# When a mixture-of-experts stage asks for its weights: behind the first row gather, an overflow block at the end, and the next layer's weights at the last split

## The edit

Three things change on SyncE's queue. The weights behind block 0's up-projections wait for the first gather of rows (`xg0`) instead of `o_ps` and `lg_ps`. The loop over overflow blocks and experts does one turn less, and the last overflow block is moved behind the last expert; VectorE's tables of row numbers, places and slot weights take the same order. And the next layer's projection weights are asked for when the last slab is split (`e_lo`), no longer when the last block's output is in SBUF (`y_sb`).

```diff
                 if l > 0:
-                    sp.wait_ge(S("y_sb"), at("y_sb", l - 1, expert_blocks(W(l - 1))))
+                    sp.wait_ge(S("e_lo"), 3 * expert_blocks(W(l - 1)))
...
                 sp.wait_ge(S("w_lo"), at("w_lo", l, SPLITS))
                 up(own(0))
-                sp.wait_ge(S("o_ps"), at("o_ps", l, tiles(l)))
+                sp.wait_ge(S("xg0"), at("xg0", l, 16))
                 up(own(1))
                 down(own(0))
-                sp.wait_ge(S("lg_ps"), at("lg_ps", l, tiles(l)))
                 for e in range(2, LEAD):
                     up(own(e))
                     down(own(e - 1))
 
                 sp.wait_ge(S("route"), at("route", l, 8))
                 n0 = issued[0]
-                with sp.Fori(0, more) as i:
+                with sp.Fori(0, more - 1) as i:
...
-                issued[0] += 6 * more
-                for e in range(LEAD + more, NE):
+                issued[0] += 6 * (more - 1)
+                for e in range(LEAD + more - 1, NE):
                     up(own(e))
                     down(own(e - 1))
+                e = bass.ds(sp.value_load(eid_i[0:1, more - 1:more], min_val=0, max_val=NE - 1), 1)
+                live = sp.value_load(live_i[0:1, more - 1:more], min_val=0, max_val=1)
+                up(e, live=live)
                 down(own(NE - 1))
+                down(e, live=live)
...
                 turns = [(slice(0, LEAD), slice(0, LEAD)),
-                         (slice(LEAD + 1, LEAD + 2 * more, 2), slice(LEAD, LEAD + more)),
-                         (slice(LEAD + 2 * more, nb), slice(LEAD + more, NE))]
-                more_turns = slice(LEAD, LEAD + 2 * more - 1, 2)
+                         (slice(LEAD + 1, LEAD + 2 * more - 2, 2), slice(LEAD, LEAD + more - 1)),
+                         (slice(LEAD + 2 * more - 2, nb - 1), slice(LEAD + more - 1, NE))]
+                more_turns = [(slice(LEAD, LEAD + 2 * more - 3, 2), slice(0, more - 1)), (slice(nb - 1, nb), slice(more - 1, more))]
...
-                    ts(tab_i[:, more_turns], psb(3)[:, 128:128 + more], float(YROWS), None, ALU.add)
-                    ts(dst_i[:, more_turns], psb(3)[:, 128 + more:128 + 2 * more], float(2 * YROWS), None, ALU.add)
-                    slot_weights(more_turns, 128 + 2 * more, more).then_inc(S("route"), 1)
+                    for b_, o_ in more_turns:
+                        ts(tab_i[:, b_], psb(3)[:, 128 + o_.start:128 + o_.stop], float(YROWS), None, ALU.add)
+                        ts(dst_i[:, b_], psb(3)[:, 128 + more + o_.start:128 + more + o_.stop], float(2 * YROWS), None, ALU.add)
+                        last = slot_weights(b_, 128 + 2 * more + o_.start, more)
+                    last.then_inc(S("route"), 1)
```

## The program it belongs to

```python
D_MODEL = 1024; N_EXPERTS = 16; TOP_K = 2; EXPERT_FF = 256

def grouped_moe(h, router_w, router_b, w1, w3, w2):
    s = jax.nn.sigmoid(jnp.einsum('bld,de->ble', h, router_w))
    ...                                     # the best group of 4 experts, its best two: idx
    w = jnp.take_along_axis(s, idx, axis=-1)
    w = w / jnp.sum(w, axis=-1, keepdims=True)
    combine = jnp.sum(jax.nn.one_hot(idx, N_EXPERTS) * w[..., None], axis=-2)
    y = jnp.zeros_like(h)
    for e in range(N_EXPERTS):
        a = jax.nn.silu(h @ w1[e]) * (h @ w3[e])
        y = y + combine[..., e:e + 1] * (a @ w2[e])
    return y

for i in range(DEPTH):
    ...
    x = x + m[:, 2] * mix                                     # mix ends in the product with w_o
    h2 = modulate(rms_norm(x, norm2_g[i]), m[:, 3], m[:, 4])
    x = x + m[:, 5] * grouped_moe(h2, ...)                    # the context stream likewise in layer 0
```

## Baseline

| | before |
|---|---|
| median of 3 runs | 2212.28 us (2208.6 to 2217.06) |
| profiled execution: its time, its span | 2215.46 us, 2213.7 us |
| TensorE (PE) busy | 2065.2 us, 93% of the span |
| weight loads into TensorE (PEld) | 1678.9 us, 76% |
| VectorE (DVE) busy | 1371.7 us, 62% |
| ScalarE (ACT) busy | 981.5 us, 44% |
| GpSimd (POOL) busy | 351.8 us, 16% |
| chain that ended last | PE 82%, DVE 7%, DMA 5%, ACT 4% |
| DMA | 316.47 MB, mean 143 GB/s |

### Profiler output for the unedited kernel

The page is one execution under the profiler, slowest core; times in us unless marked ns, Lnnn a source line. Parts: engine busy times, 40 slices in busy tenths (PEclk is TensorE's granted clock), DMA queues, the critical chain, the costliest instruction groups (busy, mean ns, idle before and its releaser), DMA issues.

```text
span 2213.7 us, 27782 instructions
## 1 busy us (share of the span) xinstructions
PE 2065.2 (93%) x10423; PEld 1678.9 (76%) x10423; DVE 1371.7 (62%) x1529; ACT 981.5 (44%) x1302; POOL 351.8 (16%) x377
## 2 busy tenths in 40 slices
PE   5879999999999999999999687999999999989994
PEld 2646788888888888878888564668888878878883
DVE  2656566666656643579999665553334454679996
ACT  3745511411121122338888565442422223448883
POOL 3200000000000000104555312000000000015562
PEclk7979999999999999999999887999999999999997
DMA  8020044534456531459756631102433433476595
GB/s 293 1 53 15 20 129 145 146 104 137 128 171 186 149 115 53 143 211 325 288 200 209 210 147 48 29 1 81 110 81 98 107 90 119 146 269 223 188 347 204
DMA packets 222886, 316.47 MB, mean 143 GB/s; under 512 B 20832, under 2 KB 162368, under 8 KB 221376
## 3 DMA queue, kind: packets, MB, share of 16 engines
q1 hardware_dynamic: 198272, 264.09, 37.5%
q0 software_dynamic: 19328, 32.08, 4.3%
q10 hardware_dynamic: 5184, 18.88, 2.2%
HBM read 353.69 MB, written 36.78 MB: 176 GB/s over the span
## 4 chain that ended last, share of the span: by engine, by line
PE 82%; DVE 7%; DMA 5%; ACT 4%; issue 2%; SPq 1%; ACTq 0%; POOL 0%; POOLq 0%; DVEq 0%
PE ps L696 37%; PE ps L686 27%; PE ps L924 4%; DMA MGZ<-in_mod_w 2%; PE ps L1169 2%; PE ps L883 1%; PE ps L775 1%; PE ps L872 1%; DVE WS L1895 1%; PE ps L908 1%; PE ps L909 1%; PE ps L910 1%; DMA MGZ<-y_rows 1%; PE ps L709 1%; DMA BR<-h_rows,tab_i 1%
## 5 line engine op out<-in xcount | busy, mean ns | idle before, releaser
L696 PE MATMUL ps<-HTH,WS 128*128 128x512 f32 (+1 forms) x2496 | 679.5, 356 | 6.8 <-DVE WS L1895 6.7
L696 PEld LDWEIGHTS ps<-HTH,WS 128*128 128x128 f32 x2496 | 444.5, 189 | 80.9 <-DVE WS L1895 10.1
L696 PE MATMUL ps<-HTL,WS 128*128 128x512 f32 (+1 forms) x1248 | 442.0, 354 | 0.0
L1417 ACT ACTIVATE WS<-RAWB 128x1536 fp32r<-128x1536 f32 (+1 forms) x122 | 156.6, 1283 | 333.8 <-PE ps L696 213.0
L686 PE MATMUL ps<-HTH,MGH 128*128 128x512 f32 x1024 | 283.3, 400 | 5.3 <-DVE MGH L2341 4.0
L1895 DVE TENSOR_TENSOR WS<-RAWB,WS 128x1536 fp32r<-128x1536 f32 (+1 forms) x122 | 183.2, 1502 | 147.5 <-ACT WS L1417 147.2
L696 PEld LDWEIGHTS ps<-HTL,WS 128*128 128x128 f32 x1248 | 236.1, 189 | 33.6 <-issue 1.2
L686 PE MATMUL ps<-HTL,MGH 128*128 128x512 f32 x896 | 259.4, 396 | 0.0
L686 PEld LDWEIGHTS ps<-HTH,MGH 128*128 128x128 f32 x1024 | 191.1, 191 | 45.2 <-DVE MGH L2341 4.3
L696 PE MATMUL ps<-BRH,WS 128*128 128x512 f32 (+1 forms) x768 | 213.3, 354 | 0.0
L1614 ACT ACTIVATE HTH<-RING 128x2048 fp32r<-128x2048 f32 x100 | 190.8, 1910 | 13.3 <-PE ps L686 13.3
(11 more groups left out here) (339 smaller groups left out, 3065.0 us busy)
## 6 DMA issues: line engine op xcount, KB each, us to landing
RING<-in_moe_w SPq DMA_DIRECT2D x300, 512.0 KB
RAWB<-in_w_in SPq DMA_DIRECT2D x112, 512.0 KB, 4.2
MGZ<-in_mod_w SPq DMA_DIRECT2D x80, 512.0 KB, 4.0
RAWB<-in_w_branch SPq DMA_DIRECT2D x64, 256.0 KB, 4.6
MGZ<-y_rows SPq DMA_DIRECT2D x20, 512.0 KB, 6.6
RAWB<-in_w_o SPq DMA_DIRECT2D x16, 512.0 KB, 3.5
HTF<-in_mod_w SPq DMA_DIRECT2D x6, 1024.0 KB
h_rows<-BR ACTq DMA_DIRECT2D x10, 512.0 KB, 10.0
```

What stands on the lines that cost most here:

```text
L696: last = mm(psb(pair)[:, c0:c1], a[:, k0 + k, :], b[:, k, c0:c1], start=(k == 0 and i == 0), stop=(k == kn - 1 and i == 2))
L1417: act_f(parts(s, words(s))[0], raw_slab(r, words(s)), ACT.Copy).then_inc(S("w_hi"), 1)
```

## A guess before measuring

TensorE was taken to bound the expert stage, but DMAs the chain where the change acts. Savings of 8.6 + 5.5 - 2, about 12 us, gave 2200 us, range 2191 to 2213.

## On the chip

Run time went down by 0.59%.

The changed kernel takes 2199.05 us (median of 6 runs, 2197.88 to 2202.03) against 2212.8 us for the kernel before (6 runs beside it): a ratio of 0.9941, 95% interval 0.9928 to 0.9954, or 13.8 us less. The profiled execution has a span of 2199.9 us against 2213.7 us. TensorE is busy for as long as before, 2064.1 us against 2065.2 us; what went is time in which it stood still.

The account below looks back on a forecast made before the run.

Parts of the forecast that it names:

- The gathers: First gather of each layer's expert stage: about 3.2 us instead of 7.5, 4.3 us saved per layer, 8.6 in all.
- The price: Expert stages: four or five slabs now come after the gather, block 1's first after about 5 us; 2 us charged for waits.
- The strongest way to the other side: Saturated overflow stretch: slab lead was needed, TensorE waits 12 us in each layer against 14 saved, 2222 us; slower 0.09.
- Between the layers: Layer 0's last scatter, 7.59 us: empty last block moves no rows and projection weights are asked for earlier, 4.5 us saved.
- The end: Layer 1's end, last scatter with the probably empty block last: 1 us more saved.

## Review

### Why the prediction was right, and which of its steps missed

The prediction was 2200 us, 12 us saved; 2199.05 us and 13.8 us were measured. The places were right: the time came from DMAs on which TensorE waited at the head of each expert stage and between the layers. Holding the weights back until the first gather has landed takes away TensorE's waits for the two gathers, 2.3 us in layer 0 and 4.5 us in layer 1; with the hold taken out of the changed kernel again those waits are back (2.7 and 4.5 us) and the ratio goes from 0.9941 (0.9928 to 0.9954) to 0.9972 (0.9959 to 0.9984). Asking for the next layer's projection weights earlier, with an overflow block last, takes 5.4 us from the passage between the layers and 1.3 us from the end. By cuts at the same places in each trace these parts make 12.5 us of the 13.8. Several of the steps came out otherwise than the prediction had them.

**The gathers.** The step said: 7.5 us each, 3.2 us with idle DMA engines, 4.3 us saved in each layer. They took 4.42 and 4.50 us, only 3 us less. The 3.2 us were taken from layer 1's last scatter, as a transfer of the same size. It is not one: it moves 0.21 MB, and the first two gathers of layer 1 move 0.59 MB together. But the size makes little of it, since with the earlier request alone the scatter of a full block (0.52 MB in the kernel before) took 3.33 us. The kernel before had the better measure, its third gather, which moves 0.29 MB with no other queue at work and takes 4.3 us. The DMA view of the kernel before, at that gather (989.7 to 994.2 us) and at the scatter (2187.44 to 2190.64 us), shows the queue's packets, MB and share of 16 engines, and then the transfer with its us to landing:

```profile
q0 software_dynamic: 144, 0.29, 24.6%
...
BR<-h_rows,idx_i POOLq DMA_INDIRECT x1, 4.3
...
q0 software_dynamic: 144, 0.21, 17.7%
...
y_rows<-MGZ,put_i POOLq DMA_INDIRECT x1, 3.2
```

So the second gather, issued 1.4 us behind the first, is hardly what keeps the first at 4.4 us. What the shorter gathers were worth shows where little is given back for them: in the changed kernel with block 1's up weights asked for early, the expert stage of layer 0 is 3.5 us shorter than before (263.0 to 259.5 us) and that of layer 1 is 4.8 us shorter (235.1 to 230.3 us), 8.3 us against the 8.6 us that the prediction had put on the two gathers. So the size was near and the reason only half right. A transfer's duration is not what the engine behind it loses: in layer 0 TensorE waited for 2.3 us of the 7.55, since it still had routing products to do, and with the wait gone its transposes start 5.3 us after the gather's issue (984.61 - 979.28). Another part came from the clock. The kernel before, layer 0: its chain right behind the gather, and then a stretch of TensorE (the granted clock is the third figure from the end):

```profile
986.85 1.79 PE ps L1169 x8
988.64 2.77 PE ps L709 x16
...
988.00:992.00 4.00, 4.00 (x24) 3.87 (x23) 2.20 (x3) 1.02 (x1) 1.23 (x2) 0.67 0.15 25
```

After its wait TensorE was granted the lower of its two levels (1.2 GHz) for a part of this stretch, 0.67 in the mean, and the eight transposes took 1.79 us. Without the wait they take 0.90 us and the sixteen products that keep it busy 1.81 us instead of 2.77: 1.9 us more. Of these 4.2 us 3.2 are left when block 1's products begin, 17.6 instead of 20.9 us after the gather's issue, because TensorE then waits for the rounding of the gathered rows.

The Trainium skill, "DMA: Bandwidth & Descriptors", section "Anatomy of one DMA — SWDGE (gpsimd) path", gives about 2.0 us fixed and the bytes over 436 GB/s; for the 0.29 MB of that lone gather this makes an estimate of 2.7 us. The trace agrees for the fixed part, since a last scatter whose block moves no rows takes 2.08 us; for the gather it does not, and the measured 4.3 us decides.

**What the prediction's sum did not have.** In layer 1 the gather is also issued earlier, 17.5 us after the w_o product instead of 19.0 us. There it had waited for the store of the normalised rows, which the same weights slowed. The kernel before, from its chain:

```profile
1939.25 12.23 DMA h_rows<-BR
```

In the changed kernel the stores of both layers take a median of 5.3 us against 10.0 us, and the chain goes through the routing instead: 1.4 us that the sum did not hold. All three profiled kernels in which weights wait for the gather show 17.5 us here, and all those without that wait 18.9 to 19.2 us.

**The price.** Charged were 2 us, with block 1's first slab there 5 us after the gather. It landed 8.4 us after it in layer 0 and 7.4 us after it in layer 1. Until it landed the engines moved about 2.4 MB (985.7 to 993.7 us, at 248, then 283, then 410 GB/s), more than twice that slab of 1 MB: the requests behind it, which SyncE issues without a wait, and the second gather shared the engines with it. The charge had taken the slab's own size over the bandwidth. With block 1's up weights alone asked for early, the expert stages were 2.3 and 1.6 us shorter than in the changed kernel, and 0.6 and 2.2 us shorter than in the kernel before with the hold alone: the price of holding those two slabs back is 3.9 us by the one profile and 2.8 us by the other, more than the charge in both. In the changed kernel a part of it in layer 0 is clock: between 997 and 1001 us TensorE had 2.35 of 4 us of work, the granted clock fell to the lower of its two levels (1.2 GHz), and block 1's 24 matmuls took 8.59 us instead of 7.34. With the hold alone, where the first slab landed 8.0 us after the gather, they took 7.37 us, so this part need not come with the hold. Three stretches of the changed kernel (the column before the last two is the granted clock):

```profile
995.00:997.00 2.00, 2.00 (x20) 1.96 (x18) 1.31 (x1) 1.74 (x3) 0.78 (x1) 1.00 1.02 418
997.00:999.00 2.00, 0.91 (x6) 0.62 (x5) 2.00 (x3) 1.63 (x2) 1.15 (x2) 0.96 1.03 377
999.00:1001.00 2.00, 1.44 (x3) 1.16 (x4) 1.98 (x2) 1.64 (x3) 0.89 (x1) 0.50 1.01 408
```

**The strongest way to the other side** was, in the prediction, that the lead of four or five slabs is needed through the filled overflow blocks. It is not: from 1020 to 1060 us the DMA engines are full and TensorE works 40.00 of 40 us, with the lead and without it. The late slabs are felt once, at block 1.

**Between the layers.** The step said 4.5 us, for two reasons together: the last block is empty, so that its scatter moves no rows, and the weights are asked for earlier. 5.4 us came, and by the traces the second reason counts for more. With the empty block last and nothing else, the last scatter still took 5.75 us, beside the projection weights, and 1.6 us were saved; with the earlier request alone, a scatter of an expert's block took 3.33 us, and 3.9 us were saved. For the scatter's duration the traffic beside it counted for more than its own bytes: from 7.6 us it fell to 3.33 us without the one and to 5.75 us without the other. What each is worth between the layers is less firm, since this passage varies by about 2 us from profile to profile, and the times do not tell the two apart: each alone measured nearly the same ratio (0.9976 for the earlier request, 0.9974 for the empty block last). What both together bring is firmer, 5.4 us in the changed kernel and again with the hold taken out of it, though 3.1 us with block 1's up weights early, where a load of the scattered rows came later. The Trainium skill, "DMA: Bandwidth & Descriptors", section "Queues, rings and completion order", says that each DMA engine goes round the queues that have work for it, a packet at a time; by that a small transfer is slowed by a large one on another queue, and the trace agrees: 5.75 us beside the weights, 2.09 us once they are asked for earlier, for the same empty scatter.

**The end.** The prediction put 1 us on layer 1's end; 1.3 us were measured: the last scatter went from 3.20 to 2.08 us, and the load behind it from 4.83 to 4.55 us.

The sum came out because its errors cancelled: by the traces 8.3 us from the gathers (said 8.6), 3.9 us given back (said 2), 1.4 us ahead of layer 1's gather (not in the sum), 5.4 us between the layers (said 4.5) and 1.3 us at the end (said 1): 12.5 us against 12.1. The price is the term that was mis-sized by most. One thing stays open: the parts alone measure more than they do together. The hold alone measured 10.8 us (ratio 0.9951, 0.9935 to 0.9967), while its stretches in the trace show 7.0 us and the difference between the changed kernel with and without it 0.31%, 6.9 us. The empty block last measured 5.8 us alone (2.7 in the trace) and the earlier request 5.3 us, so the three parts add up to 21.9 us alone and made 13.8 us together. One stretch that nothing touches, the projections of layer 1, varies by 2.6 us between two profiles of the same kernel, so the profiles do not settle what the rest is.

### What to carry to other kernels

When a DMA stands on the chain, ask for how long the engine behind it waits, what it would do next and at which clock: that is what can be saved, not the transfer's duration. Prefetch that was asked for early was paid for here by the small transfers beside it (gathers of 7.5 us instead of 4.4), so ask for what is needed next in a gap ahead of them (here two slabs, which did not delay the gather), hold back only the rest, and send a large request before or after a small urgent one, not with it. Take the price of a transfer from one of its own kind: a gather alone took 4.3 us here where a scatter took 3.2. Where a change has several parts, cut the traces at the same places and let each part run alone; a total that fits can be made of errors that cancel. Take more than one profile of a kernel before a difference of 2 us is put down to an edit.

### What the runs showed of the hardware

A scatter with nothing to move is not free, and its time depends on its neighbours: 2.08 us with quiet DMA engines, 5.75 us beside three projection loads. Its bytes count for little next to that: 3.20 us for 0.21 MB with quiet engines. A gather of 0.29 MB with no other queue at work takes 4.3 us, longer than that scatter. The first of several slabs asked for one right after the other landed late: 8.4 us after the gather that released it, for 1 MB, while the engines moved about 2.4 MB in all.
